# Second attention: the query projection as seven block products, with the query transposes placed inside the last key product

## The edit

The query product of 256x1024 by 1024x1024 is split in two by two blocks and made from seven block products of four k blocks each, by Strassen's scheme in the Winograd form. Four sums of blocks of `normed_t` are made by VectorE, four of blocks of the weights by Pool (one of them in place of a weight block). Products 1 and 2 share a bank: ScalarE copies product 1 out before product 2 is added to it. VectorE adds the rest of the products up; three of the four query tiles then lie in SBUF, not in PSUM. The key tiles 0 and 1 to 3 stand between and behind the products, and the query transposes are issued half way through key tile 3. The scaled copies of the transposed queries move ahead of VectorE's work on key tile 3. The first expert load of the next layer waits for the last block product, since its place now holds sums of weights; before, it waited for the previous layer's last use.

```diff
@@ -2342,31 +2342,83 @@
-        AT_QUERIES = ((0, 0), (1, 0), (0, 1), (1, 1))
-        at_bank = lambda n, t: 2 - 2 * n + t
+        AT_IDLE = CST[:, CONST_AT["decay0"][0]:][:, 0:7680]
+        ATA = {(t, h): HT[:, 4 * h:4 * h + 4, P * t:P * t + P] for t in range(2) for h in range(2)}
+        ATS = {i: block4(AT_IDLE[:, 512 * i - 512:512 * i]) for i in (1, 2, 3, 4)}
+        ATT = {2: block4(Z[:, 2048:4096]), 3: block4(AT_IDLE[:, 3584:5632]), 4: block4(AT_IDLE[:, 5632:7680])}
+        ATU, ATW = AT_IDLE[:, 2048:2560], AT_IDLE[:, 2560:3072]
+        ATBANK = {1: 0, 2: 0, 3: 3, 6: 1, 5: 2, 7: 1, 4: 2}
+        AT_SUM = lambda n, t: WQ[:, t, 512 * n:512 * n + 512]
+
+        def at_blocks():
+            w0, w1 = [W(f"at.q{n}").rearrange("p (k n) -> p k n", k=8) for n in range(2)]
+            return w0[:, 0:4], w1[:, 0:4], w0[:, 4:8], w1[:, 4:8]
+
+        def at_pool(po, p):
+            w11, w12, w21, w22 = at_blocks()
+            po.wait_ge(sems["dve"], upto("dve", "moe0.end"))
+            for n in range(2):
+                po.wait_ge(ring_sem[slot_of[f"at.q{n}"]], need[f"at.q{n}"])
+            p.step(po.tensor_tensor(ATT[3], w22, w12, ALU.subtract))
+            p.settle()
+            p.step(po.tensor_tensor(w12, w12, w11, ALU.subtract))
+            p.settle()
+            p.step(po.tensor_tensor(ATT[2], w22, w12, ALU.subtract), "at.t2")
+            p.settle()
+            p.step(po.tensor_tensor(ATT[4], w21, ATT[2], ALU.subtract), "at.t4")
+
         WPAIRS = [(t, c) for t in range(2) for c in range(8)]
 
         def at_pe(te):
             pe, p = te.eng, te.p
-            for n, t in AT_QUERIES:
...
-                    norm_pe(te, "n.mix1", (0,))
-                    te.idle_product(6, 512)
-                    te.idle_product(6, 256)
-                rows(te, f"at.q{n}", t, at_bank(n, t), ("dve", f"at.qn{n}{t}"), last=t == 1,
-                     within=(0 if (n, t) == (1, 0) else -1, lambda: norm_pe(te, "n.mix1", (1,))))
-                if (n, t) == (0, 1):
-                    norm_pe(te, "n.mix1", (2, 3))
-            for t in range(4):
-                rows(te, "at.kv", t, 4 + t, ("dve", f"at.kn{t}"), last=t == 3)
-            for t in range(2):
-                for n in range(2):
-                    b = 2 * t + n
-                    pe.wait_ge(sems["dve"], upto("dve", f"at.qr{n}{t}"))
-                    te.take(b, "dve", f"at.qt{n}{t}")
-                    for c in range(4):
-                        m = pe.transpose(PS[:, b, P * c:P * c + P], WQ[:, t, 512 * n + P * c:512 * n + P * c + P], ident)
-                    p.step(m, f"at.qtr{n}{t}")
+            w11, t1, w21, w22 = at_blocks()
+
+            def query(which, left, right, *keys):
+                for k in range(4):
+                    m = pe.matmul(PS[:, ATBANK[which], :], left[:, k, :], right[:, k, :], start=which != 2 and k == 0, stop=k == 3,
+                                  skip_group_check=which == 2)
+                p.step(m, f"at.p{which}", *keys)
+
+            norm_pe(te, "n.mix1", (0,))
+            te.idle_product(6, 512)
+            te.idle_product(6, 256)
+            te.weights("at.q0")
+            te.take(0, "dve", "at.qn00")
+            pe.wait_ge(sems["dve"], upto("dve", "n.mix1.ht0"))
+            query(1, ATA[0, 0], w11)
+            norm_pe(te, "n.mix1", (1,))
+            pe.wait_ge(sems["act"], upto("act", "at.v"))
+            pe.wait_ge(sems["act"], upto("act", "n.mix1.ha0"))
+            query(2, ATA[0, 1], w21)
+            norm_pe(te, "n.mix1", (2, 3))
+            te.weights("at.q1")
+            te.take(3, "dve", "at.qs10")
+            pe.wait_ge(sems["dve"], upto("dve", "at.s4"))
+            query(3, ATS[4], w22)
+            rows(te, "at.kv", 0, 4, ("dve", "at.kn0"))
+            pe.wait_ge(sems["pool"], upto("pool", "at.t2"))
+            te.take(1, "dve", "at.u")
+            query(6, ATS[2], ATT[2])
+            te.take(2, "dve", "at.w")
+            query(5, ATS[1], t1)
+            pe.wait_ge(sems["pool"], upto("pool", "at.t4"))
+            te.take(1, "dve", "at.u7")
+            query(7, ATS[3], ATT[3])
+            te.take(2, "dve", "at.qs01")
+            query(4, ATA[1, 1], ATT[4], "at.q0.used", "at.q1.used")
+
+            def query_turns():
+                for t in range(2):
+                    for n in range(2):
+                        b = 2 * t + n
+                        pe.wait_ge(sems["dve"], upto("dve", f"at.qr{n}{t}"))
+                        te.take(b, "dve", f"at.qt{n}{t}")
+                        for c in range(4):
+                            m = pe.transpose(PS[:, b, P * c:P * c + P], WQ[:, t, 512 * n + P * c:512 * n + P * c + P], ident)
+                        p.step(m, f"at.qtr{n}{t}")
+
+            for t in range(1, 4):
+                rows(te, "at.kv", t, 4 + t, ("dve", f"at.kn{t}"), last=t == 3, within=(4 if t == 3 else -1, query_turns))
...
-            for n, t in AT_QUERIES:
-                ac.wait_ge(sems["pe"], upto("pe", f"at.q{n}.t{t}"))
-                squares(at_bank(n, t), f"at.q{n}{t}", 512)
+            def queries(n, t):
+                if (n, t) == (0, 0):
+                    ac.wait_ge(sems["pe"], upto("pe", "at.p2"))
...
+            ac.wait_ge(sems["pe"], upto("pe", "at.p1"))
+            p.step(ac.activation(ATU, PS[:, 0, :], ACT.Copy), "at.v")
+            queries(0, 0)
+            keys(0)
+            queries(1, 0)
+            queries(1, 1)
+            queries(0, 1)
+            for t in range(1, 4):
+                keys(t)
...
+            dv.wait_ge(sems["act"], upto("act", "n.mix1.ha0"))
+            p.settle()
+            p.step(dv.tensor_tensor(ATS[1], ATA[1, 0], ATA[1, 1], ALU.add))
+            p.step(dv.tensor_tensor(ATS[3], ATA[0, 0], ATA[1, 0], ALU.subtract))
+            p.settle()
+            p.step(dv.tensor_tensor(ATS[2], ATS[1], ATA[0, 0], ALU.subtract))
+            p.settle()
+            p.step(dv.tensor_tensor(ATS[4], ATA[0, 1], ATS[2], ALU.subtract), "at.s4")
+            mixer_in(2)
+            mixer_in(3)
...
-            for n, t in AT_QUERIES:
-                head_norm(f"at.q{n}{t}", PS[:, at_bank(n, t), :], 8, 8 * (2 * n + t), prm("qg2"), f"at.qn{n}{t}")
-                rotate(t, 8, [WQ[:, t, 512 * n:512 * n + 512].rearrange("p (h e) -> p h e", h=8)], f"at.qr{n}{t}")
-                if (n, t) == (1, 0):
-                    mixer_in(2)
-                    mixer_in(3)
-            for t in range(4):
+            def summed(which, dst, part, key):
+                dv.wait_ge(sems["pe"], upto("pe", f"at.p{which}"))
+                p.settle()
+                p.step(dv.tensor_tensor(dst, part, PS[:, ATBANK[which], :], ALU.add), key)
+
+            def queries(n, t):
+                head_norm(f"at.q{n}{t}", AT_SUM(n, t) if n or t else PS[:, 0, :], 8, 8 * (2 * n + t), prm("qg2"), f"at.qn{n}{t}")
+                rotate(t, 8, [AT_SUM(n, t).rearrange("p (h e) -> p h e", h=8)], f"at.qr{n}{t}")
...
+            queries(0, 0)
+            keys(0)
+            dv.wait_ge(sems["act"], upto("act", "at.v"))
+            summed(6, ATU, ATU, "at.u")
+            summed(5, ATW, ATU, "at.w")
+            summed(3, AT_SUM(1, 0), ATW, "at.qs10")
+            queries(1, 0)
+            summed(7, AT_SUM(1, 1), ATW, "at.qs11")
+            summed(7, ATU, ATU, "at.u7")
+            queries(1, 1)
+            summed(4, AT_SUM(0, 1), ATU, "at.qs01")
+            queries(0, 1)
+            keys(1)
+            keys(2)
             for t in range(2):
                 for n in range(2):
                     dv.wait_ge(sems["pe"], upto("pe", f"at.qtr{n}{t}"))
                     p.step(dv.tensor_scalar(WQT[:, 4 * n:4 * n + 4, P * t:P * t + P], PS[:, 2 * t + n, :].rearrange("p (c t) -> p c t", c=4),
                                             0.125, None, ALU.mult), f"at.qt{n}{t}")
+            keys(3)
...
                     sp.wait_ge(sems["pe"], upto("pe", self.done_with(n - self.ns)))
                 elif home == "free":
                     if self.l:
-                        sp.wait_ge(sems["pe"], upto("pe", moe[0].done_with(moe[0].last_in(0))))
+                        sp.wait_ge(sems["pe"], upto("pe", "at.p4"))
                 elif home in ("tables", "parts"):
                     sp.wait_ge(sems["dve"], upto("dve", "at.y3"))
...
                     po.dma_start(GB[ROOM * q:ROOM * q + ROOM, 0, :], mod_dram[0, q % 2:q % 2 + 1, D * 5:D * 6].to_broadcast([ROOM, D])).then_inc(gate_loaded[1], 16)
                 moe[0].pool(po)
             if on("at"):
-                po.wait_ge(sems["dve"], upto("dve", "moe0.end"))
+                at_pool(po, p)
                 gate_rows(po, 2, 1, 2)
             if on("out"):
                 po.wait_ge(sems["dve"], upto("dve", "at.res11"))
```

More of the change, by code:

```diff
@@ L2350, in at_pe @@
             pe, p = te.eng, te.p
-            for n, t in AT_QUERIES:
-                if (n, t) == (0, 0):
-                    norm_pe(te, "n.mix1", (0,))
-                    te.idle_product(6, 512)
```

(24 more changed lines are left out.)

## The computation

```python
def project_q(h, w_qkv, q_g):
    b_, l_, _ = h.shape
    q = (h @ w_qkv[:, :Q_DIM]).reshape(b_, l_, N_HEADS, HEAD_DIM)
    return rms_norm_2(q, q_g)
...
def window_attention(hl, hc, w_qkv, q_g, k_g, sink, w_o, need_ctx_out):
    B, L, _ = hl.shape
    Lc = hc.shape[1]
    scale = HEAD_DIM ** -0.5
    cos, sin = axial_rope_tables(L)
    ql = apply_axial_rope(project_q(hl, w_qkv, q_g), cos, sin) * scale
    kl, vl = project_kv(hl, w_qkv, k_g)
    kl = apply_axial_rope(kl, cos, sin)
    kc, vc = project_kv(hc, w_qkv, k_g)
...
```

## Where the time went without the edit

| | before |
|---|---|
| time, median of 3 (lowest to highest) | 2078.83 us (2078.7 to 2079.57) |
| profiled execution, its own time | 2077.93 us |
| its span | 2076.0 us |
| TensorE matmuls, busy | 1871.1 us (90%) |
| VectorE, busy | 1017.4 us (49%) |
| ScalarE, busy | 305.8 us (15%) |
| GpSimd (Pool), busy | 37.7 us (2%) |
| chain that ended last | PE 78%, DMA 15%, DVE 3%, ACT 2% |
| 1500 to 1536 us: PE, DVE, ACT busy; DMA share | 36.00, 24.26, 3.20 us; 0.32 |
| 1536 to 1600 us: PE, DVE, ACT busy; DMA share | 60.56, 43.06, 41.00 us; 0.10 |
| 1700 to 2000 us: PE busy; DMA share | 175.58 us; 1.01 |

### Profiler output for the unedited kernel

The page is one execution under the profiler, slowest core; times in us unless marked ns, Lnnn a source line. Parts: engine busy times, 40 slices in busy tenths (PEclk is TensorE's granted clock), DMA queues, the critical chain, the costliest instruction groups (busy, mean ns, idle before and its releaser), DMA issues.

```text
span 2076.0 us, 22873 instructions
## 1 busy us (share of the span) xinstructions
PE 1871.1 (90%) x9395; PEld 1037.4 (50%) x9395; DVE 1017.4 (49%) x1847; ACT 305.8 (15%) x705; POOL 37.7 (2%) x53
## 2 busy tenths in 40 slices
PE   9999999999999999999999999999999966556558
PEld 6758874556588845884533333333456522122222
DVE  5538888467388885646633333333565411011111
ACT  2221110227211103011100000000235200000000
POOL 0000000000000000000100000000000000000000
PEclk9999999999999999999999999999999987888789
DMA  9457886451378864321999999999821899999998
GB/s 327 150 199 267 284 301 223 150 188 42 105 262 287 298 230 168 133 108 67 345 422 426 427 426 426 426 425 421 323 88 70 355 427 427 426 427 426 426 426 345
DMA packets 150442, 607.34 MB, mean 293 GB/s; under 512 B 14871, under 2 KB 65751, under 8 KB 124608
## 3 DMA queue, kind: packets, MB, share of 16 engines
q1 hardware_dynamic: 145808, 595.90, 73.3%
q0 software_dynamic: 4432, 9.84, 1.3%
q10 hardware_dynamic: 96, 0.10, 0.0%
HBM read 606.46 MB, written 3.31 MB: 294 GB/s over the span
## 4 chain that ended last, share of the span: by engine, by line
PE 78%; DMA 15%; DVE 3%; ACT 2%; issue 1%; SPq 1%; DVEq 0%
PE psum L1186 15%; PE psum L2977 15%; PE psum L551 9%; PE psum L3009 7%; DMA ring<-in_w 6%; PE psum L1126 6%; PE psum L2019 4%; DMA arena<-in_w 4%; PE psum L3071 4%; DMA consts<-in_w 3%; PE psum L2106 2%; PE psum L611 2%; DMA normed_t<-in_w 1%; PE psum L690 1%; PE psum L1476 1%
## 5 line engine op out<-in xcount | busy, mean ns | idle before, releaser
L1186 PE MATMUL psum<-normed_t,ring 128*128 128x256 f32 x1408 | 306.4, 380 | 0.0
L1186 PEld LDWEIGHTS psum<-normed_t,ring 128*128 128x128 f32 x1408 | 266.9, 190 | 43.5 <-issue 7.2
L2977 PE MATMUL psum<-ring,arena 128*32 128x512 f32 (+1 forms) x752 | 233.4, 665 | 56.5 <-DMA normed_t<-in_w 20.0
L1037 DVE SCALAR_TENSOR_TENSOR arena<-ring,silu_c,arena 128x1024 f32<-128x1024 f32 x168 | 204.7, 1278 | 0.0
L551 PE MATMUL psum<-ring,normed_t 128*128 128x512 f32 x448 | 196.2, 594 | 4.3 <-DMA ring<-in_ab_w_in 1.5
L2977 PE MATMUL psum<-consts,arena 128*32 128x512 f32 (+1 forms) x288 | 146.4, 666 | 21.3 <-DMA ring<-in_w 21.3
L2977 PE MATMUL psum<-arena 128*32 128x512 f32 (+1 forms) x300 | 115.1, 667 | 34.3 <-DMA arena<-in_w 19.9
L3480 DVE TENSOR_TENSOR resid<-resid,psum 128x512 f32<-128x512 f32 x128 | 79.6, 682 | 129.2 <-PE psum L3071 129.2
L2977 PEld LDWEIGHTS psum<-ring,arena 128*32 128x32 f32 (+1 forms) x752 | 62.5, 131 | 155.8 <-issue 155.8
L551 PEld LDWEIGHTS psum<-ring,normed_t 128*128 128x128 f32 x448 | 83.6, 190 | 105.2 <-issue 103.5
L3496 DVE TENSOR_TENSOR scaled<-scaled,psum 128x512 f32<-128x512 f32 x24 | 16.5, 688 | 197.8 <-PE psum L2977 197.8
(11 more groups left out here) (642 smaller groups left out, 2890.4 us busy)
## 6 DMA issues: line engine op xcount, KB each, us to landing
ring<-in_w SPq DMA_DIRECT2D x84, 2048.0 KB, 29.8
arena<-in_w SPq DMA_DIRECT2D x34, 2048.0 KB, 28.2
consts<-in_w SPq DMA_DIRECT2D x25, 2048.0 KB, 31.8
ring<-in_w_mod SPq DMA_DIRECT2D x24, 2048.0 KB, 7.9
ring<-in_ffn_w_up SPq DMA_DIRECT2D x44, 1024.0 KB, 7.7
normed_t<-in_w SPq DMA_DIRECT2D x17, 2048.0 KB, 30.0
ring<-in_w SPq DMA_DIRECT2D x21, 1024.0 KB, 27.0
ring<-in_ffn_w_down SPq DMA_DIRECT2D x10, 2048.0 KB, 7.8
```

Source lines behind the costliest of these rows:

```text
L1037: ins = dv.scalar_tensor_tensor(out=acc, in0=w, scalar=sc, in1=acc, op0=ALU.mult, op1=ALU.add)
L1186: m = pe.matmul(PS[:, b, 256 * hf:256 * hf + 256], w[:, hf, k, P * cc:P * cc + P], HT[:, k, 0:T], start=(k == 0), stop=(k == KC - 1))
L2977: m = pe.matmul(PS[r, 2 + q, :], self.XT[c % 2][k // 4][:, k % 4, r], self.weights(c, q, h, FE * k, FE), start=k == 0, stop=k == KC - 1)
```

## On the chip

The edit cost 0.76% of the run time.

The kernel after takes 2094.97 us (median of 4 executions, 2090.77 to 2096.66), the kernel before beside it 2078.98 us: a ratio of 1.0076, 95% interval 1.0064 to 1.0088. So it is slower, by about 16 us. Four later executions gave 2092.46 us (2091.2 to 2093.8) against 2080.05 us, which is 12.4 us.

The account below looks back on a forecast made before the run. The prediction took TensorE to bound the kernel where the change acts. Its terms, -3.4 + 1.9 + 2.2 + 0.5 = +1.2 us, gave 2080.0 us, no change within 0.2%, range 2076.8 to 2082.8.

Parts of the forecast that it names:

- Pool's sums start when the stage starts, well ahead of their products.: In the attention stage, Pool's sums of weight blocks would be ready well before TensorE's products need them; no cost in the sum.
- the strongest way to slower: Pool and VectorE hinder each other at SBUF, sums come late, TensorE waits 4 us more: 2084 us; slower overall 0.08.
- The saving of four of 32 k blocks: In the query product on TensorE, Strassen's scheme needs 28 k blocks for 32, at 0.86 us each: 3.4 us less.
- The cost of the query transposes: Sixteen query transposes, formerly free after the last key product, now stand ahead of its end on TensorE: 1.9 us more.
- The second product's wait for ScalarE's copy of the first: The second product shares a bank with a copy issued behind ScalarE's square of the fourth tile: 2.2 us of idle TensorE.
- VectorE's idle time of 4.01 us before the last key tile: Ten additions, nearly 7 us, and a late last query tile use up this slack; final chain about 0.5 us later.
- The weight load that starts later: The delayed weight load has 60 us of nearly idle DMA queues to land in; no cost in the sum.

## Looking back

### Why the prediction was wrong

Forecast were 2080.0 us, no change, in a range of 2076.8 to 2082.8; measured were 2094.97 us, and 2092.46 us in four later executions.

**The main cause.** Pool's four sums of weight blocks, 4.5 us each, hold VectorE: three of its operations, two scalings of 128x1024 and one of 128x16, which alone take 0.75, 0.75 and 0.17 us, took 3.29, 4.81 and 4.51 us, each ending within 0.6 us of the end of a Pool sum. TensorE waits for them, 3.76 us before the last transposes and 5.80 us before the third block product. With the Pool sums alone left out (plain weight blocks multiplied in their place), the scalings took 0.75 us, both waits vanished, the stage from the first query product to the output projection fell from 133.58 to 122.91 us (120.42 before), and the kernel took 2080.45 us, 1.0007 of the kernel before (0.9997 to 1.0017).

The Trainium skill, "SBUF — State Buffer", section "Who interferes with whom", says that VectorE in its two-port forms, or with two inputs in SBUF against a GpSimd instruction that reads SBUF, contends with GpSimd for a shared port pair, and that the second to come is blocked for the whole instruction of the first. The trace agrees: 4.81 us for a scaling of 0.75 us, ending 0.55 us after Pool's sum, and with Pool's sums cut into pieces of 256 columns the same scalings took 0.75 and 1.03 us.

**The step that failed** is "Pool's sums start when the stage starts, well ahead of their products." It is true, and it asked the wrong question: whether Pool would be late for TensorE, not what Pool would do to VectorE while it ran. The sum put that at nothing; measured were waits of 3.76 and 5.80 us. Hindrance between the two was named as the strongest way to slower, priced at 4 us of late block sums, and slower had a chance of 0.08. But Pool held whole VectorE instructions until its own ended, and the ones it met first were the scalings that TensorE's order now needs early. The trace of the kernel before could not price it: Pool issued transfers there and, but for four fills of 128x1, computed nothing, so the overlap was untested, and that alone called for a wider range.

**The clock** was no term of the sum. Behind the waits the third product ran in part at the lower level (granted clock 0.60 from 1494 to 1506 us) and took 5.38 us for 3.60, which with the transposes before it is about 2.2 us. Keeping TensorE busy with idle products in the waits restored that product to 3.67 us, but the clock then fell later, and the time stayed (2093.36 us against 2092.46 for the unchanged kernel beside it).

**What held.** The saving of four of 32 k blocks, 3.4 us: a block product of four took 3.44 us. The cost of the query transposes ahead of the last key product's end, put at 1.9 us, measured 1.74 us. The second product's wait for ScalarE's copy of the first, put at 2.2 us, measured 2.11 us. VectorE's idle time of 4.01 us before the last key tile is gone, and the last key transposes came 0.3 us later after the key work than before (3.89 us for 3.60, from the end of the last key product to the last batch of key transposes), where 0.5 was put. The weight load that starts later cost nothing: from the output projection to the end 477.6 us against 477.9. These terms sum to a kernel of about 2080 us, and without Pool's sums 2080.45 us was measured. That it comes so near is in part luck: in that kernel's trace the stage was 2.5 us longer than before, 1.6 of it idle products at a lower clock, which no term foresaw.

**What stays open.** The first four executions lie 16 us above before, the next four 12.4 us, and the stage in the two profiled ones is 13.2 and 13.1 us longer. The remaining few us differ between executions and, in the profiled ones, arise ahead of the stage: over all variants it started between 1475.9 and 1482.8 us, before anything of the change had run. The kernel after and the one with idle products, whose stages are equal, took 2092.07 and 2096.56 us in profiled executions where the stage started at 1477.8 and 1482.7 us. Why the start differs stays open.

### What to carry to other kernels

Work put on an idle Pool is not free: ask which VectorE operations run during it, whether they scale from SBUF to SBUF or have both inputs there, and whether another engine waits for them soon. Where they must overlap, short Pool instructions limit the hold (2083.97 us with pieces of 256 columns against 2094.97 with 2048), and a place where VectorE has slack hides it (2080.01 us for the old kernel with the same Pool sums beside it). Starting Pool's work 11 us later only moved the collision to other operations (2090.34 us).

### What the runs showed of the hardware that was not expected

- The size of the held operation does not matter: a VectorE operation on 128x16 took 4.51 us beside a Pool sum and 0.17 us without, one on 128x8 2.32 us. Not held were scalings that read PSUM (eight in 2.64 us with and without Pool), reciprocals of 128x1 (0.15 us) and a product with one operand in PSUM (0.69 us).
- Pool loses too: sums of 4.51 us took 4.84 and 4.87 us where a VectorE operation got in first. In pieces of 256 columns it lost more, on average 1.00 us a piece beside the scalings and two-input additions and 0.72 us in the sum before them.
- The same wait of 2.11 us before the second product was followed by a product of 3.70 us in four traces and of 5.40 us in one, and the wait of 2.4 us before the last key transposes by idle products of 1.88 us in the kernel after and of 3.50 us without Pool's sums. So a lower clock after a short wait could not be read from the length of the wait alone.
